# Feed-forward stage of an encoder layer: 22 channel tiles in rounds of 4, 4, 4, 5, 5 in place of 5, 5, 5, 5, 2

### What does this kernel compute?

```python
def depthwise_conv(x, w, b, left, right):
    S = x.shape[1]
    xp = jnp.pad(x, ((0, 0), (left, right), (0, 0)))
    out = xp[:, 0:S] * w[0] + b
    for k in range(1, w.shape[0]):
        out = out + xp[:, k:k + S] * w[k]
    return out

    # in hybrid_layer, after mixer and cross-attention:
    gu = rms_norm(x, ffn_norm) @ w_up
    gu = depthwise_conv(gu, ffn_conv_w, ffn_conv_b, FFN_CONV // 2, FFN_CONV // 2)   # width 3
    g, u = gu[..., :D_FF], gu[..., D_FF:]
    x = x + (jax.nn.silu(g) * u) @ w_down
```

### What was edited?

The list of rounds gets other sizes. The sum stays 22 and the number of rounds stays 5, so matmuls, adds, loads and stores keep their number; the order of the steps, the number of matmuls in each down tile and the number of up steps of each round (5 per channel tile) follow from the list. The largest round still has 5 channel tiles, so that buffers are as before.

```diff
--- before.py
+++ after.py
@@ -331,7 +331,7 @@
             q0, n = qblocks[b]
             return (MIXL3 if k < 4 else ON3)[:, k % 4, q0:q0 + n]
 
-        ROUNDS = [5, 5, 5, 5, 2]
+        ROUNDS = [4, 4, 4, 5, 5]
         NR = len(ROUNDS)
         R0 = [sum(ROUNDS[:r]) for r in range(NR)]
         regs[:] = [[ckvn_o, kt0_o]]
```

### Where does the old version spend its time?

One profiled execution on the slowest core, in us unless ns is written; L12 is line 12 of the kernel. 1 busy time (PEld: TensorE's weight loads), 2 busy tenths in 40 slices (PEclk: granted clock), 3 DMA queues, 4 the chain that ended last, 5 costly groups with the idle time before them and its releaser, 6 DMA issues.

```text
span 2620.4 us, 38690 instructions; the slowest of 8 cores (2610.7 to 2620.4 us)
## 1 busy us (share of the span) xinstructions
PE 2129.6 (81%) x10777; PEld 929.4 (35%) x10777; DVE 1686.7 (64%) x2874; ACT 1938.0 (74%) x2321; POOL 468.9 (18%) x408
## 2 busy tenths in 40 slices
PE   3656556662269999999999999999688699999985
PEld 1222222220134343434343434353244345555542
DVE  2898989999755454545454545431356489898975
ACT  3778778898569999999999999989455455444420
POOL 4333333553200202020202020200100011011000
PEclk9877777875569999999999999999889899999998
DMA  6322232220200021000001000023100334233206
GB/s 141 49 37 40 41 46 33 37 33 5 34 13 8 7 27 33 8 11 8 11 8 11 8 11 7 11 65 55 52 1 1 32 45 53 25 45 37 25 9 129
DMA packets 110091, 81.83 MB, mean 31 GB/s; under 512 B 62208, under 2 KB 102656, under 8 KB 109888
## 3 DMA queue, kind: packets, MB, share of 16 engines
q0 software_dynamic: 83056, 46.67, 14.1%
q1 hardware_dynamic: 26832, 32.68, 6.3%
HBM read 117.54 MB, written 8.46 MB: 48 GB/s over the span
## 4 chain that ended last, share of the span: by engine, by line
PE 49%; ACT 17%; DVE 17%; issue 12%; DMA 2%; POOL 1%; DVEq 1%; ACTq 0%; SPq 0%; POOLq 0%
PE psum L1038 13%; ACT arena L1455 12%; PE psum L1050 11%; PE psum L1244 7%; PE psum L1258 4%; PE psum L904 3%; DVE arena L1654 3%; DVE arena L1777 3%; DVE arena L2089 2%; DMA arena<-w_in 2%; PE psum L1195 1%; PE psum L919 1%; PE psum L1176 1%; PE psum L1178 1%; DVE arena L2073 1%
## 5 line engine op out<-in xcount | busy, mean ns | idle before, releaser
L1455 ACT ACTIVATE arena<-psum,arena 128x1024 bf16<-128x1024 f32 x1024 | 1058.1, 1114 | 33.7 <-PE psum L1038 24.1
L1038 PE MATMUL psum<-arena 128*128 128x512 bf16 x2048 | 612.4, 380 | 14.2 <-ACT arena L1455 7.8
L1050 PE MATMUL psum<-arena 128*128 128x512 bf16 x2048 | 608.0, 379 | 1.3 <-ACT arena L1455 0.4
L1549 ACT ACTIVATE arena<-psum,arena 128x410 f32<-128x410 f32 (+1 forms) x220 | 150.3, 695 | 258.7 <-PE psum L1244 219.0
L1244 PE MATMUL psum<-arena 128*128 128x412 bf16 (+1 forms) x1760 | 323.9, 337 | 5.5 <-DVE arena L2089 2.0
L2089 DVE SCALAR_TENSOR_TENSOR arena<-psum,arena 128x410 f32<-128x410 f32 (+1 forms) x440 | 274.7, 643 | 46.5 <-ACT arena L1549 23.0
L1050 PEld LDWEIGHTS psum<-arena 128*128 128x128 bf16 x2048 | 199.4, 97 | 248.6 <-issue 10.7
L904 PE MATMUL psum<-arena 128*128 128x512 bf16 (+1 forms) x1008 | 249.5, 407 | 19.3 <-DVE arena L1625 13.8
L1038 PEld LDWEIGHTS psum<-arena 128*128 128x128 bf16 x2048 | 143.6, 97 | 285.3 <-issue 267.3
L1244 PEld LDWEIGHTS psum<-arena 128*128 128x128 bf16 x1760 | 169.0, 97 | 147.7 <-issue 16.1
L919 PE MATMUL psum<-arena 128*128 128x512 bf16 (+2 forms) x176 | 65.1, 476 | 166.7 <-ACT arena L1333 133.2
(11 more groups left out here) (247 smaller groups left out, 2777.3 us busy)
## 6 DMA issues: line engine op xcount, KB each, us to landing
arena<-xt POOLq DMA_DIRECT2D x20, 1024.0 KB, 10.2
arena<-w_up POOLq DMA_DIRECT2D x44, 256.0 KB, 5.2
arena<-roots SPq DMA_DIRECT2D x35, 205.0 KB, 4.3
arena<-xt SPq DMA_DIRECT2D x4, 1640.0 KB, 10.0
out<-arena SPq DMA_DIRECT2D x16, 410.0 KB, 15.9
arena<-w_down POOLq DMA_DIRECT2D x22, 256.0 KB, 10.5
arena<-w_in SPq DMA_DIRECT2D x1, 3072.0 KB, 21.4
arena<-w_in SPq DMA_DIRECT2D x1, 2048.0 KB, 14.3
```

Of the source, the lines that this page charges most:

```text
L1038: ins = pe.matmul(ps[2 * (i % 2) + half], lhsT=kt[:, t * 128:(t + 1) * 128], rhs=qt[:, q0 + 512 * half:q0 + 512 * (half + 1)], start=True, ...
L1050: ins = pe.matmul(ps[4 + half], lhsT=vv3[:, t, :], rhs=PT[i % 4][:, 512 * half:512 * (half + 1)], start=(t == 0), stop=(t == NKT - 1))
L1455: act.activation(out=PT[i % 4], in_=psum[:, b:b + 1024], func=AF.Exp, scale=RK[h][:, i % NKT:i % NKT + 1]).then_inc(ex.s, ex.tick(i))
L1549: act.activation(out=c_[:, 0:n], in_=ps[(2 * it + s) % 5][:, 1:n + 1], func=AF.Identity, scale=PP[:, fwo + 3 * chn + 1:fwo + 3 * chn + 2], ...
```

### What were the times without the change?

| quantity | value |
|---|---|
| time, median of 3 | 2627.56 us (2627.08 to 2630.32) |
| the profiled execution's own time | 2621.96 us |
| its span on the slowest core (core 2) | 2620.4 us |
| spans of all cores | 2610.7 to 2620.4 us |
| PE busy over the span | 2129.6 us (81%) |
| DVE busy | 1686.7 us (64%) |
| ACT busy | 1938.0 us (74%) |
| granted TensorE clock, mean of core 2 | 0.905 of full speed |
| up matmuls, L1244 | 1760, from 2103.4 to 2569.4 us |
| down matmuls, L1258 | 880, from 2189.9 to 2594.8 us |
| adds of the down tiles, L2105 | one for each of the 40 tiles in each of 5 rounds |

### What was expected?

VectorE was taken to pace round 0, TensorE to be full from round 1, and VectorE's adds and the stores to bound the end. Terms -20.5 - 11 - 1.5 + 5 = -28 us gave 2600 us, 2593 to 2613 in 8 of 10 cases.

### Did it help?

The edit saved 1.1% of the run time.

| quantity | before | after |
|---|---|---|
| time, median of the executions of this comparison | 2630.32 us | 2599.51 us |
| ratio after / before | | 0.9889, 95% interval 0.9874 to 0.9905 |
| the profiled execution's own time | 2621.96 us | 2599.51 us |
| span of core 2 | 2620.4 us | 2595.2 us |
| first up step to first matmul of the last up step, core 2 | 2103.6 to 2566.8: 463.2 us | 2105.0 to 2540.5: 435.5 us |

A forecast was written before the change was run, and what follows sets the result against it.

The forecast's parts named there:

- 120 down matmuls leave the path before the last round's down tiles: Feed-forward stage: 120 down matmuls move from before the last up step to behind it, taking 20.5 us off the path.
- Crowding of five down tiles per up step: Last round before the change: the crowded round disappears, saving up to 1.4 us in each of eight steps, 11 us.
- Five fewer steps at VectorE's pace in round 0: Round 0, paced by VectorE: 5 fewer up steps, each 3.02 us against 2.74, saving 1.5 us.
- A charge of 5 us because both engines are nearly full in rounds 1 to 3: Rounds 1 to 3: VectorE and TensorE need nearly equal time per step, so 5 us of loss was charged.
- The 14 us that the last down tiles take longer are hidden behind the stores: Tail: last down tiles take 34.2 us for 20.4, but stores need some 41 us, so these 14 us stay hidden.
- The other side: Strongest counter-case: longer tail not hidden (+14 us), 61 active steps of rounds 1 to 3 lose 0.3 us each (+18), giving 2632 us.

### Why was the prediction right?

The prediction gave 2600 us, and the changed kernel takes 2599.5 us. That the two agree to a microsecond is in part luck: the terms below miss by up to 3 us to both sides. The stage works in up steps (16 matmuls of one channel tile in one window) and down tiles (one matmul per channel tile of the round, then an add by VectorE); its rounds are counted from 0. The main cause of the gain is that the feed-forward stage no longer has a round of only two channel tiles. Such a round puts 40 down tiles beside 10 up steps, where TensorE waits for VectorE, and it leaves 40 down tiles of 2 matmuls each, which run at VectorE's pace wherever they stand. With the round of two moved to the middle (rounds 5, 5, 2, 5, 5) the kernel was only 5.5 us faster than before; with rounds 5, 4, 4, 4, 5 it was 24 us faster (18 to 31) and with 4, 4, 4, 5, 5 29 us (25 to 33); the times of these two, 2598.9 and 2599.5 us, are the same.

- **120 down matmuls leave the path before the last round's down tiles, 20.5 us.** This was right, but with a condition that the sum did not name. The matmul's pace is unchanged in rounds 1 to 4 (117 counted in 20 us). The 0.171 us read from that count is a little low, as it includes matmuls under way at the edges: from start to start it is 0.174 us, and the term 20.9 us. Between first and last up step lie 435.5 us instead of 463.2 us. In the variant with the small round in the middle the same 120 matmuls stood behind the last up step, and the stage up to there was only 6.5 us shorter (456.7 us), as TensorE's waits for the adds had grown from 13.3 to 22.3 us. Work moved away from TensorE is worth its time only if VectorE can feed what remains.
- **Crowding of five down tiles per up step costs up to 11 us.** The size is right and shown by itself: with at most three down tiles behind a step and all else as before, that stretch took 65.5 us in place of 76.0 us and the kernel was 11 us faster (6 to 16). PE's waits for the adds in it fell from 10.4 us in 8 waits to 2.5 us in 3. The sum came to its 11 us as up to 1.4 us in each of eight steps, from two steps that stand 8.45 us apart. The five that follow stand 8.1 us apart, 1.0 us over the 41 x 0.174 = 7.1 us of their matmuls, and the first wait of the round, 3.83 us, makes up the rest: right in total, not in its parts. In the crowded steps TensorE runs 15 matmuls, three down tiles, and then waits for an add which VectorE, working in order, does behind the taps of the up step. The waits end at the add that frees the bank of a down tile three back, as the down tiles have three PSUM banks in turn. They do not come from VectorE's load: with the round of two moved to the middle, VectorE is busy for 12.9 us of 20 in it. That a fourth bank, or another order on VectorE, would remove them was not tried. The Trainium skill, page Perfetto Trace Analysis, section Optimization Strategy, says that the same gap repeating on an engine that should be saturated can mean too little SBUF or PSUM for the next tile. The trace agrees as to the gap: 0.81 to 0.82 us before the fourth down tile in five up steps one after the other.
- **Five fewer steps at VectorE's pace in round 0, 1.5 us.** Of about the right size. In round 0 a step takes VectorE 3.10 us from start to start (2143.28 to 2146.38 us before), not 3.02, against 16 x 0.174 = 2.78 us of TensorE, which gives 1.6 us. With round 0 kept at five channel tiles and the fourth round cut to four, first to last up step took 438.0 us in place of 435.5 us.
- **A charge of 5 us because both engines are nearly full in rounds 1 to 3.** This step gave too much and put it in the wrong place. The terms without it are 20.5 + 10.5 + 1.5 = 32.5 us, and 29.5 us were measured up to the last round's down tiles, so that the charge is 3 us. Inside the rounds there is none: 117 matmuls in 20 us with VectorE at 18.96 us of 20. Most of it sits at the starts of rounds, where VectorE comes out of up steps that it paces itself: waits for a bank there are 5.7 us in four rounds (1.57 us in round 1), where they were 2.9 us in three (0.96 us in round 1; 13.3 us less the 10.4 of the round of two). Ahead of the last round's down tiles TensorE also waits 2.10 us for the product of the last up step.
- **The 14 us that the last down tiles take longer are hidden behind the stores.** Right in the main: the last add starts 35 us behind the first down tile of the last round, where it was 20 us, and from that down tile to the end of the stage it takes 2.9 us more, against the none that was forecast: the first store is issued 0.6 us later behind it, and the stores take 45.2 us in place of 42.9. With 16 of 20 stores left out of both kernels, the change was worth 14.7 us on core 2 in place of 26.6 us, and 15.0 in place of 25.6 us in the mean of the 8 cores. So some two fifths of its gain depend on stores that outlast the arithmetic, by 24 us on core 2 before.
- **The other side, a tail that is not hidden (14 us) and 0.3 us lost in each step of rounds 1 to 3 (18 us).** Neither came: the tail grew by 2.9 us, and inside the rounds no pace was lost. The steps with down tiles in rounds 1 to 3 are 18 + 18 + 23 = 59, not 61, which leaves the 18 us.

Together: the forecast gain was 28 us and the stage on core 2 gave 26.6 us, 1.5 us more than forecast ahead of the last round's down tiles (29.5 us, as the charge was too high) and 2.9 us less in the tail. In the mean of the 8 cores it gave 25.6 us.

### What carries over to other kernels?

Where a loop over rounds overlaps one round's second phase with the next round's first phase, and the second phase costs a fixed number of operations on another engine however small the round is, a small remainder round is paid twice: its own steps are crowded, and its second phase has too little matmul work per add. Divide evenly instead. If an output transfer outlasts the arithmetic, the last round may be a large one, as in both even divisions here; an even division with a smaller last round was not run. Before a balanced division is rejected because two engines are estimated within 5% of each other, look for the waits at the starts of the rounds, since the steady part can stay at full pace.

### What did the runs show of the hardware?

- VectorE at 18.96 us busy in 20 us did not slow TensorE, which kept 117 matmuls in 20 us. At 18.65 us in round 0 VectorE was the pace: TensorE passed 105, and VectorE shows no wait (2120 to 2160 us before). With down tiles of 2 matmuls beside the up steps, VectorE was at 18.88 us and TensorE passed 95. The busy share alone does not tell these apart; the count of matmuls does.
- Adds of 408 columns that follow each other without a wait come at 20.42 us / 41 = 0.50 us each, though one alone is listed with 0.58 us.
- The stores of 8.39 MB took 42.9 us from the first issue to the end of the span before and 45.2 us after (2549.96 to 2595.2), 196 and 186 GB/s, with all 8 cores storing. The first store is issued 2.1 us behind the last round's first down tile before and 2.7 us after, and the pairs then come at 1.7 us in place of 1.0 us. The Trainium skill, page HBM Reference, section Specifications (TRN2), gives about 358 GB/s effective per core. The means of the stretches shown above are lower, 177 to 211 GB/s. An estimate by that figure of the Trainium skill's page HBM Reference would be 8.39 MB / 358 GB/s = 23 us, less than the 35 us of the last down tiles, and the longer tail would then have shown in the time; the measurement decides against it. The rate is not steady: in slices of 1.4 us on core 2 before it runs from 137 to 325 GB/s and is highest near the end. What holds the stores at this rate was not tried.
